# The reciprocal of the softmax denominators in four parts, spread over four steps of an attention loop

**Trace summary.** One profiled execution on the slowest core, in us unless ns is written; L12 is line 12 of the kernel. 1 busy time (PEld: TensorE's weight loads), 2 busy tenths in 40 slices (PEclk: granted clock), 3 DMA queues, 4 the chain that ended last, 5 costly groups with the idle time before them and its releaser, 6 DMA issues. The chain is left out here.

```text
span 858.0 us, 16579 instructions; the slowest of 8 cores (843.2 to 858.0 us)
## 1 busy us (share of the span) xinstructions
PE 813.6 (95%) x6526; PEld 732.2 (85%) x6526; DVE 496.6 (58%) x1053; ACT 373.3 (44%) x644; POOL 266.1 (31%) x259
## 2 busy tenths in 40 slices
PE   3999999999999999899999999999799999999997
PEld 3989998989898998899866666778479999999997
DVE  4673206566567787734248659866445667674341
ACT  4773224345354553463454535332435354552330
POOL 1675126564444422200033324100200455540000
PEclk9999999999999999999958769989889999999999
DMA  6753676789778867854486315758885344546520
GB/s 187 233 162 84 176 217 211 200 215 284 228 198 256 225 181 213 213 133 136 115 267 177 88 35 126 210 198 295 303 311 182 122 175 162 183 154 240 197 75 26
DMA packets 101981, 158.57 MB, mean 185 GB/s; under 512 B 11932, under 2 KB 82812, under 8 KB 94208
## 3 DMA queue, kind: packets, MB, share of 16 engines
q1 hardware_dynamic: 98832, 149.05, 57.3%
q0 software_dynamic: 3072, 8.46, 3.8%
HBM read 123.62 MB, written 42.21 MB: 193 GB/s over the span
## 5 line engine op out<-in xcount | busy, mean ns | idle before, releaser
L1014 PE MATMUL proj_z<-proj_w_hi,proj_x_hi_head 128*128 128x256 f32 (+1 forms) x672 | 197.4, 294 | 19.1 <-DVE proj_x_lo_head L754 13.5
L1015 PE MATMUL proj_z<-proj_w_lo,proj_x_hi_head 128*128 128x256 f32 (+1 forms) x672 | 190.4, 283 | 0.0
L1016 PE MATMUL proj_z<-proj_w_hi,proj_x_lo_head 128*128 128x256 f32 (+1 forms) x672 | 190.0, 283 | 0.0
L1014 PEld LDWEIGHTS proj_z<-proj_w_hi,proj_x_hi_head 128*128 128x128 f32 x672 | 128.0, 190 | 25.1 <-issue 16.5
L623 ACT ACTIVATE all_slot_y<-proj_z,proj_rstd 128x256 f32<-128x256 f32 (+2 forms) x116 | 54.5, 472 | 180.9 <-PE proj_z L1016 150.5
L1015 PEld LDWEIGHTS proj_z<-proj_w_lo,proj_x_hi_head 128*128 128x128 f32 x672 | 128.7, 192 | 0.3
L1016 PEld LDWEIGHTS proj_z<-proj_w_hi,proj_x_lo_head 128*128 128x128 f32 x672 | 128.1, 191 | 0.0
L730 POOL TENSOR_TENSOR proj_head_rstd<-proj_head_sum,proj_minus_half 128x4 f32<-128x4 f32 (+2 forms) x68 | 70.2, 1033 | 103.0 <-DVE proj_head_sum L783 101.7
L1985 POOL TENSOR_TENSOR all_slot_r<-all_slot_r,fin_rstd 128x264 f32<-128x264 f32 x32 | 52.0, 1644 | 92.1 <-ACT all_slot_r L1964 92.1
L747 DVE SCALAR_TENSOR_TENSOR proj_w_lo<-proj_w_raw,proj_g_attn,proj_w_hi 128x256 fp32r<-128x256 f32 (+1 forms) x96 | 41.6, 493 | 33.2 <-ACT proj_w_hi L601 32.2
L1240 POOL TENSOR_TENSOR att_acc<-att_pt,att_acc 128x512 f32<-128x512 f32 x28 | 36.6, 1305 | 67.2 <-ACT att_pt L1324 56.1
(11 more groups left out here) (331 smaller groups left out, 2347.4 us busy)
## 6 DMA issues: line engine op xcount, KB each, us to landing
all_slot_raw<-in_w_late SPq DMA_DIRECT2D x35, 1024.0 KB, 4.9
proj_w_raw<-in_w_units SPq DMA_DIRECT2D x22, 512.0 KB
scratch_kt<-proj_z_two SPq DMA_DIRECT2D x72, 128.0 KB
all_early_first<-in_x_tiles SPq DMA_DIRECT2D x16, 512.0 KB, 4.2
scratch_pages<-all_early_first SPq DMA_DIRECT2D x32, 256.0 KB
out_v<-all_slot_y SPq DMA_DIRECT2D x52, 128.0 KB
all_slot_ka<-scratch_kt SPq DMA_DIRECT2D x6, 1024.0 KB, 7.6
all_early_first<-in_upto SPq DMA_DIRECT2D x16, 256.0 KB
```

What stands on the lines that cost most here:

```text
L1014: pe.matmul(out, hi, w1, start=(k == 0), stop=False)
L1015: pe.matmul(out, hi, w2, start=False, stop=False)
L1016: mm = pe.matmul(out, lo, w1, start=False, stop=(k == KC - 1))
```

**Old kernel.**

| what | value |
|---|---|
| time, median of 3 | 858.99 us |
| profiled execution | 859.75 us, span of its slowest core (core 5) 858.0 us |
| PE busy | 813.6 us (95%) |
| DVE busy | 496.6 us (58%) |
| ACT busy | 373.3 us (44%) |
| POOL busy | 266.1 us (31%) |
| reciprocal, 128x256 | x4, 1757 ns each, first at 463.9 us, last at 545.9 us |
| product with it, 128x256 | x8, 424 ns each |

**Task.**

```python
s = jnp.einsum('bqhd,bkhd->bhqk', qi, k, preferred_element_type=jnp.float32) * scale
s = s + ci[..., :, None] - c_k[..., None, :]
s = jnp.where(kpos[None, :] <= qpos[:, None], s, NEG_INF)
p = jax.nn.softmax(s, axis=-1)
return jnp.einsum('bhqk,bkhd->bqhd', p, v.astype(jnp.float32))
```

**Change tried.** For pairs 0, 1 and 2 the reciprocal is taken in four instructions of 64 columns, one at the end of each of steps 2 to 5 of the following pair, and the product with it is taken at the end of step 6. Pair 3, whose `finish` falls into the first pair of group B, and group B itself stay as they were. The semaphore `inverted` is counted accordingly.

```diff
+INVERT_PARTS = 4
+        def inverted_by(n):
+            return n + 1 + (INVERT_PARTS - 1) * min(n + 1, PAIRS - 1)
+            def invert(n, part):
+                if part == 0:
+                    if n >= 1:
+                        dve.wait_ge(o_out, n)
+                    dve.wait_ge(den_done, n + 1)
+                w = OWN // INVERT_PARTS
+                dve.reciprocal(rden[:, w * part:w * (part + 1)], x_ps[:, DEN][:, w * part:w * (part + 1)]).then_inc(inverted, 1)
+
+            def divide(n):
+                dve.wait_ge(inverted, inverted_by(n))
+                dve.wait_ge(pv, STEP_BASE[n + 1])
+                dve.tensor_tensor(c["o"][:, n, 0:OWN], o_ps[n % 2][:, 0:OWN], rden[:, :], ALU.mult).then_inc(o_out, 1)
...
-                if s == den_at(n) and n >= 1:
+                if group(n) == 0 and n >= 1:
+                    if 0 <= s - den_at(n) < INVERT_PARTS:
+                        invert(n - 1, s - den_at(n))
+                    if s == den_at(n) + INVERT_PARTS:
+                        divide(n - 1)
+                elif s == den_at(n) and n >= 1:
                     finish(n - 1)
...
-                    pe.wait_ge(inverted, n)
+                    pe.wait_ge(inverted, inverted_by(n - 1))
```

More of the change, by code:

```diff
@@ L1409, in finish @@
                     dve.reciprocal(rden[:, :], x_ps[:, DEN]).then_inc(inverted, 1)
-                    dve.wait_ge(inverted, n + 1)
+                    dve.wait_ge(inverted, inverted_by(n))
                     dve.wait_ge(pv, STEP_BASE[n + 1])
```

**After the run.** Change in run time: -0.93%.

The changed kernel takes 850.94 us (median), the kernel before 858.73 us in the same comparison. The ratio is 0.9907, with a 95% interval of 0.988 to 0.9935: 5.6 to 10.3 us faster. The profiled execution of the changed kernel took 848.08 us.

What follows compares the result with a forecast made beforehand. The prediction took TensorE to bound the stretch of group A, with VectorE close behind. From 859 us it took 3 us for waits and 7 us for the clock, giving 849 us, with 841 to 858 us in 8 of 10 cases.

Steps and rivals of the forecast that it cites:

- the time would be 849 us: Whole kernel: 849 us forecast from 859 us, 841 to 858 us in 8 of 10 cases.
- the larger chance (0.56): Whole kernel: faster by over 1% with a chance of 0.56; within 1% 0.38, slower by over 1% 0.06.
- two waits of 1.3 us go: TensorE behind the first and second reciprocals: waits of 1.36 us each mostly go once the block is cut.
- a further wait of about 0.5 us belongs to the same backlog and goes too: TensorE, on both occasions: a further wait in the same backlog, counted at about 0.3 us each in the 3 us.
- the pieces cost VectorE well under 1 us: VectorE in the following pair: four pieces of about 0.44 us; total work grows by well under 1 us.
- the clock falls because of the waits, and that about half of what core 5 lost (7 us) comes back in the time: TensorE's clock on core 5, behind both waits: 13.6 us lost, of which about half, 7 us, is won.
- the clock might fall anyway, behind smaller waits: Strongest miss, steps 3 to 5 or group B's start: 1 to 3 us won or 7 us lost, 856 to 866 us.

**Why the prediction was right, and which of its terms were off.**

The main cause: a block of 2.2 us on VectorE (reciprocal 1.76 us, product 0.42 us) kept it from reducing low scores, both banks of these stayed full, and TensorE, the bounding engine, waited 1.3 us behind it, twice in pairs 1 to 3; behind 11 of 16 such waits TensorE's granted clock fell from 2.4 to 1.2 GHz and stayed there for 4 to 15 us. Spreading the reciprocal and its product took both waits away and the falls with them. The runs that show it: with the four parts kept but put back together in one step, the kernel took 857.55 us and its ratio to the kernel before was 1.0 (0.996 to 1.004); with the reciprocal taken twice it took 865.62 us, ratio 1.0112; the change itself has 0.9907 (0.988 to 0.9935). Splitting is not needed for all of it: with only the product moved, four steps later, and the reciprocal left whole, each wait shrank to 0.8 us, the clock fell behind none of the 16, and the ratio was 0.9941 (0.9914 to 0.9968). That interval overlaps the change's, so how much of the time the four parts add to this stays open.

- **That the time would be 849 us.** It is 850.94 us, some 8 us won where 10 were forecast. The gain of 0.93% lies just short of the line of 1%, above which I had put the larger chance (0.56).
- **That two waits of 1.3 us go.** They went, on every core.
- **That a further wait of about 0.5 us belongs to the same backlog and goes too.** This step failed. The wait of 0.51 us stands in the first step of a pair, some 10 us ahead of the reciprocal, where VectorE masks and reduces at once. The change made it 1.0 us: the product, now at the end of step 6, makes VectorE's last add ahead of the masks start just behind GpSimd's add instead of just ahead of it, the add takes 1.69 us instead of 0.69 us, and VectorE comes late to what it must hand TensorE for the next pair. Why it takes longer there, the runs don't isolate. With the product alone moved to step 6 and the reciprocal left whole, the same wait was 1.0 us; with the product left in step 2 and the reciprocal replaced by a copy it was 0.5 us. So the waits between the first reciprocal and the fourth fell from 3.7 to 1.5 us, 2.2 us and not 3.
- **That the pieces cost VectorE well under 1 us.** They cost 0.42 us per pair (4 x 0.545 against 1.76 us), and there was room for them: no wait appeared in steps 2 to 5. Together in one step the four took only 1.79 us; the extra is paid where each is separated from the others. The Trainium skill, "Vector Engine (DVE) Microarchitecture Reference", section 5.2, puts about 75 ns on each instruction behind another for built-in operations of one and two sources; for these reciprocals in a row the run shows (1.79 - 1.76) / 3 = 0.01 us, so the measurement decides here.
- **That the clock falls because of the waits, and that about half of what core 5 lost (7 us) comes back in the time.** For the falls behind the reciprocals the mechanism was right. The 7 us were half of one core's loss, a guess, and too large for most cores: core 5's own stretch from the first reciprocal to the fourth went from 82.0 to 67.8 us, 12 us of it by the clock, but the median core's from 75.0 to 70.1 us, 2.7 us of it by the clock. From the time, 7.8 us shorter in the medians, 5.6 us are left beside the 2.2 us of waits. The Trainium skill, "TensorE: Matmul & The Clock Gate", "What's actually happening", says that the gate starts from the slow state and that activity of the array releases it, with two rates, 1.2 and 2.4 GHz; on the two rates the trace agrees, with 0.50 and 1.00 in the windows that lie wholly on one side of a change.
- **That the clock might fall anyway, behind smaller waits.** Some of it did. Behind the new wait of 1.0 us it fell on 1 of 8 cores, and on 3 of 8 when the changed kernel was profiled again; and where the first pair of group B begins it fell for 11 us on 3 of 8 cores, whose stretch is 71.8 us and not 67.8 us, and on 3 more for 4 to 5 us. The waits there are only 0.29 and 0.16 us, and they and such falls stand in the kernel before as well (on 1 of 8 cores for 11 us, on 3 for 4 to 5 us).

The gain in this stretch is 4.9 us in the median core and 76.2 - 70.0 = 6.2 us in the mean, each from a single profiled execution. The second measurement of the changed kernel bears this out: there the mean span of the 8 cores fell by 6.5 us, from 848.6 to 842.1 us, which fits a gain that lies nearly all in this stretch. (The two profiled executions differ by more, 9.1 us in the mean span, but 2.4 us of that lie ahead of the stretch, where the kernels are the same.) The time is that of the slowest of 8 cores, and the kernel before lost most on exactly the core that was slowest; that is where the time can win more than the mean. How falls of the clock elsewhere, which differ from one execution to the next, add to it, the runs don't tell.

**What to carry to other kernels.**

Where TensorE runs through two buffers that another engine empties, look for the longest block that this engine executes between two emptyings: that block, not the engine's busy share (58% here), makes TensorE wait. Cut it where the loop has room, the cheapest piece first (here the product alone already ended the falls behind it), and then look at what the moved rest delays. The wait itself may be the smaller half of the price: read the granted clock in windows right behind it, on all cores.

**What I had not expected of the hardware.**

Behind the reciprocal the clock's answer to a wait of TensorE was steep. By the length of the wait:

| wait, us | kernel | clock fell behind it |
|---|---|---|
| 3.08 and 3.15 | reciprocal taken twice | 16 of 16 |
| 1.32 and 1.39 | four parts in one step | 10 of 16 |
| 1.29 and 1.36 | before | 11 of 16 |
| 0.78 and 0.84 | only the product moved | 0 of 16 |

Moving only the product took 0.5 us off each of the two waits, but 4 to 5 us off the time (851.48 against 855.72 us in the medians; 0.9941 of 855.72 is 850.7 us), and the stretch went from 75.0 to 71.6 us though its waits only went from 3.7 to 3.2 us. Waits of 1.0 us at the start of pair 2, in the three profiled executions that had them, were followed by a fall on 5 of 24 cores; waits of 0.51 us there, in the other four, on none of 32. Core 4 of the kernel with only the product moved shows such a case, in windows of 3 us (columns as above):

```profile
473.00:476.00 3.00, 2.00 (x15) 1.48 (x11) 3.00 (x5) 0.73 (x2) 1.12 (x2) 1.00 0.85 269
476.00:479.00 3.00, 3.00 (x13) 1.64 (x14) 2.15 (x5) 0.63 (x1) 0.47 (x1) 0.57 1.05 318
479.00:482.00 3.00, 3.00 (x20) 2.12 (x20) 2.65 (x5) 1.26 (x2) 1.22 (x1) 0.86 0.23 46
```

TensorE is busy 2.00 us of the first 3 at the full clock, and then all of the next 3 at little over half of it.

The length of a single wait does not decide it by itself, though. At the start of pair 4, the first of group B, every one of the seven profiled executions has waits of 0.29 and 0.16 us, and behind them the clock fell for 11 us on 21 of 56 cores: on 8 of 8 with the reciprocal taken twice, on 1 of 8 before and on 3 of 8 after the change. Elsewhere waits of 0.51 us and more passed without a fall.

Once fallen, the clock stayed low for as little as 4 us and as long as 15 us, though TensorE never stood still in between on core 5 of the kernel before. Three windows of that core show it, two inside falls and one behind the second:

```profile
467.00:470.00 3.00, 3.00 (x12) 1.43 (x13) 1.68 (x5) 0.00 (x0) 0.00 (x0) 0.50 0.17 68
...
503.00:506.00 3.00, 3.00 (x14) 1.87 (x14) 1.29 (x2) 0.26 (x1) 0.33 (x1) 0.50 0.00 0
...
512.00:515.00 3.00, 3.00 (x25) 2.10 (x26) 2.50 (x6) 2.78 (x4) 1.44 (x2) 1.00 0.00 0
```

All three are full of matmuls, but 12 and 14 of them start where 25 start at the full clock (they are not the same mix). What decides how long a fall lasts, and why one core falls and its neighbour, with the same wait, does not, stays open.
